# First 1024 tokens in another order: two channel groups over both token groups, x's tiles 4 to 7 loaded and transposed ahead

## The chip, the cores and the metric

The kernel runs on the 8 cores of one Trainium2 chip, one batch element per core. Every core runs the same program on its own 2048 tokens. The time is the device time of the slowest core, in microseconds.

## What is computed

A decoder block. Two mixers read the same RMS-normalised input (16 learned meta tokens are put ahead of the 2048 tokens and dropped again), their outputs share one output projection, and a SwiGLU feed-forward follows:

```
xn = rms_norm([meta, x])
b_gate, c_gate, h_a, glu_val, glu_gate = split(xn @ w_in)        # 512 channels each
y_a = b_gate * causal_depthwise_conv(c_gate * h_a, conv_a_w)      # width 3
g   = glu_val * sigmoid(glu_gate)
z   = causal_depthwise_conv(g, conv_b_w) + conv_b_bias            # width 31
y_b = silu(layer_norm(z))
h   = x + rms_norm(concat(y_a, y_b) @ w_out)
out = h + rms_norm((silu(hn @ w_gate) * (hn @ w_up)) @ w_down),   hn = rms_norm(h)
```

The change concerns only the first part: the normalisation and transposition of x, and g and z.

## The kernel before

Each engine has its own hand-written program; semaphores tie them together, and each engine runs its program strictly in the order written. So the order of the lines is the order of the work, and a wait on one engine holds up all that stands behind it there.

**x.** Sixteen tiles of 128 tokens (numbered 1 to 16 as n; tile 0 are the meta tokens). SyncE loads them into 8 slots (`load_x`, L324). ScalarE squares and sums a tile (`x_sq`) and makes its reciprocal root by Ln and Exp (`x_rs`); VectorE scales it (`x_norm`, L849), TensorE transposes it in eight matmuls (`x_tr`, L407) into bank 4 or 5, and VectorE copies the bank into xnT (`x_copy`, L859). Tiles 1 to 4 are done one by one ahead of everything; the others in groups of four (t = 1, 2, 3) at places of the main loop given by `X_AT`. A transpose waits until its bank has been copied: `x_tr(n)` waits for the copy of n - 2.

**Units.** The second mixer works in 16 units of 128 channels (cc) by 512 tokens (tg), in the order cc first: unit m is cc = m % 4, tg = m // 4. For a unit TensorE makes two projections of eight matmuls each, the value half and the gate half (`glu_v`, `glu_g`, both in `proj`, L400); for tg = 0 the 16 meta tokens come along (L456). ScalarE takes the sigmoid of the gate half, VectorE multiplies (`glu`, L876). SyncE writes the product to DRAM (`write_g`, L347) and reads it back, shifted, in three copies (`read_g`, L358); GpSimd copies a fourth part (`copy_g`, L278). From these TensorE makes the conv of unit m - 3 (`conv`, 32 matmuls, L473) after unit m. ScalarE then takes the conv out with its bias and squares it (`conv_out`), and VectorE adds up sums for the LayerNorm (`ln_add`, L896 and L900; channel group 0 has none).

A value half may begin when the bank of two units before has been read by VectorE, and a token group when its tiles are in xnT:

```
def glu_v(m):
    if m >= 2:
        pe.wait_ge(s_glu, m - 1)
```

**Weights.** The eight chunks of the second mixer's projections (value and gate half of each channel group) are loaded by GpSimd's queue (`load_bchunk`, L231): the first at once, the second once x's tile 2 has landed, the others once tile 3 has. They share the DMA engines with x, and GpSimd builds the conv weights (L258) behind them.

**Afterwards** come the first mixer's units, with the LayerNorm applied between them in 16 pieces (`ln_pieces`), the output projection (L586) and the feed-forward (L400, L630).

**What keeps TensorE warm.** `keep_busy` puts filler matmuls behind the transposes of tiles 1 to 4 (L430).

Of the kernel before, what the change touches and what calls it, by code (L numbers as in the profile page):

```python
# [15 lines left out]
NG = S // 512  # L16
# [19 lines left out]
def build_nc():  # L36
# [156 lines left out]
    def bank_meta(cc, gate):  # L193
        return banks[6 + cc % 2][:, 16 * gate:16 * gate + NMETA]

# [11 lines left out]

    def adds(m):
        return 3 * (m // 4) + m % 4
# [12 lines left out]
    def pool_prog(pool):  # L222
# [22 lines left out]
        pool.wait_ge(d_x[2], 16)  # L245
        for j in range(2, 8):
            load_bchunk(j)

# [8 lines left out]
        for cc in range(4):  # L257
# [3 lines left out]
                               op=ALU.mult).then_inc(s_w4, 1)  # L261


        def copy_g(m):
            pool.wait_ge(s_glu, m + 1)
            if m == 0:
                pool.wait_ge(s_w4, 4)
            else:
                pool.wait_ge(s_gh, min(m, 12))
            if m < 4:  # L270
                pool.wait_ge(s_glum, m + 1)
                pool.wait_ge(s_zero, NRG)
            else:
                pool.wait_ge(s_bz, m - 3)
            for q in range(4):
                if 4 * m + q > 0:
                    pool.wait_ge(s_gc, 4 * m + q)
                pool.tensor_copy(g4[m % NRG][96:128, q, :],  # L278
                                 gt[m % NRG][32 * q:32 * q + 32, 18:18 + G4W]).then_inc(s_gc, 1)
            if m < 12:  # L280
                pool.wait_ge(d_gw[m % NRG], 16 * (m // 4 + 1))
                pool.wait_ge(s_gc, 4 * m + 4)
                pool.tensor_copy(gt[m % NRG][:, 15:GOFF], gt[m % NRG][:, 527:527 + 31]).then_inc(s_gh, 1)

# [38 lines left out]
    def sp_prog(sp):  # L323
# [16 lines left out]
        def write_g(m):  # L340
            cc, tg = m % 4, m // 4
            sp.wait_ge(s_glu, m + 1)
            if tg == 0:
                sp.wait_ge(s_glum, cc + 1)
                sp.wait_ge(s_zero, NRG)
            c0 = 0 if tg == 0 else GOFF
            sp.dma_start(out=gd[cc, :, c0 + 512 * tg:GOFF + 512 * (tg + 1)],  # L347
                         in_=gt[m % NRG][:, c0:GOFF + 512]).then_inc(d_gw[m % NRG], 16)


        def read_g(m):
            cc, tg = m % 4, m // 4
            sp.wait_ge(d_gw[m % NRG], 16 * (m // NRG + 1))
            if m >= NRG:
                sp.wait_ge(s_bz, m - NRG + 1)
            for s4 in range(3):
                u0 = 15 + tg * 512 + s4
                sp.dma_start(out=g4[m % NRG][32 * s4:32 * s4 + 32, :, :],  # L358
                             in_=gd[cc, :, u0:u0 + G4W].rearrange("(q c) u -> c q u", q=4)).then_inc(d_g4[m % NRG], 16)

        for m in range(NU):
            write_g(m)
            if m >= 1:
                read_g(m - 1)

            if m < 8:
                load_x(8 + m)
        read_g(NU - 1)
        sp.wait_ge(s_xn, NT + 1)
# [27 lines left out]
    def pe_prog(pe):  # L397
# [30 lines left out]
        def keep_busy(count):  # L428
            for _ in range(count):
                pe.matmul(banks[7][:, 0:128], ident_b[:, :], ident_b[:, :], start=True, stop=True)  # L430

        pe.wait_ge(s_ident, 2)
        keep_busy(24)
        x_tr(0)
        for n in range(1, 5):
            x_tr(n)
            keep_busy(8)


        def glu_v(m):  # L440
            if m >= 2:
                pe.wait_ge(s_glu, m - 1)
            else:
                pe.wait_ge(s_gain, 2)
            proj(banks[m % 2], wb[2 * (m % 4)], xnT, NMETA + m // 4 * 512, 512, s_bv)

        def glu_g(m):
            if m >= 2:
                pe.wait_ge(s_sig, m - 1)
            proj(banks[2 + m % 2], wb[2 * (m % 4) + 1], xnT, NMETA + m // 4 * 512, 512, s_bg)  # L450

# [9 lines left out]
        def conv(m):  # L461
            cc = m % 4
            pe.wait_ge(s_w4, cc + 1)
# [5 lines left out]
            else:  # L469
                pe.wait_ge(s_glum, 3 + m)  # L470
            for k in range(NM):
# [5 lines left out]
        for m in range(NU):  # L477
            cc, tg = m % 4, m // 4
# [39 lines left out]
        def ln_sums(tg):  # L518
            if tg == 0:
                pe.wait_ge(s_onesr, 1)  # L520
                pe.wait_ge(s_zb, 16)
                pe.wait_ge(s_sq, 16)
            pe.wait_ge(s_zs, 3 * tg + 3)
# [4 lines left out]
            pe.wait_ge(s_zz, 3 * tg + 3)  # L528
            if tg >= 1:
# [105 lines left out]
    def act_prog(act):  # L635
# [35 lines left out]
        x_rs(0, 1, 16, 1, NMETA)  # L671
        for n in range(1, 5):
            x_sq(n)
# [14 lines left out]
        def conv_out(m):  # L688
            cc, tg = m % 4, m // 4
            act.wait_ge(s_bz, m + 1)  # L690
# [11 lines left out]
        for m in range(NU):  # L702
            for t in range(1, NG):
                if m == X_AT[t]:
                    x_sq(4 * t + 1)
                    x_sq(4 * t + 2)
                if m == X_AT[t] + 1:
                    x_sq(4 * t + 3)
                    x_sq(4 * t + 4)
                    x_rs(4 + t, 4 * t + 5, 4 * t, 4, 128)  # L710
            if m < 4:
                glu_meta(m)
            glu(m)
            if m >= AHEAD:
# [111 lines left out]
    def dve_prog(dve):  # L826
# [37 lines left out]
        for n in range(2, 5):  # L864
            x_norm(n)
            x_copy(n - 1)
        x_copy(4)


        def glu(m):  # L870
            dve.wait_ge(s_sig, m + 1)
            dve.wait_ge(s_bv, m + 1)
            if m >= NRG:
                dve.wait_ge(d_gw[m % NRG], 16 * (m // NRG))
                dve.wait_ge(s_gh, m - 3)
            dve.tensor_tensor(out=gt[m % NRG][:, GOFF:GOFF + 512], in0=banks[m % 2][:, :], in1=tmpA[m % 2][:, :],  # L876
                              op=ALU.mult).then_inc(s_glu, 1)
# [242 lines left out]
```

## Time and profile before

| what | before |
|---|---|
| median of 3 runs, us | 739.16 (738.43 to 740.53) |
| the profiled execution, us | 736.11 |
| span of its slowest core (3), us | 734.5 |
| spans of the 8 cores, us | 733.7, 730.9, 732.6, 734.5, 728.5, 730.6, 733.7, 728.6 |
| TensorE busy on core 3 | 711.2 us, 97% of the span |
| VectorE, ScalarE, GpSimd busy | 40%, 32%, 21% |
| share of TensorE in the chain that ended last | 89% |

The span is the time from the first to the last instruction of a core; the execution's own time is 1.6 us longer. Times within a trace count from the span's start. A row of a timeline gives the start, the duration, the engine, the line, the operation and its tiles, and in square brackets how long the engine had been idle and whom it had waited for.

### The profile page before, as it was taken

What the parts mean: (1) busy time and instruction counts of PE and PEld (TensorE: products, weight loads), DVE (VectorE), ACT (ScalarE), POOL (GpSimd) and SP (SyncE); (2) the same over time, 40 slices, a digit from 0 to 9 for tenths busy, and PEclk for the clock granted to TensorE, in tenths of its full rate; (3) what the DMA queues carried; (4) which work ended last, traced back from release to release, by engine and by line L of the source; (5) the groups of instructions that cost most, each with busy time, mean ns of one, the idle gap of its engine ahead of it and who ended that gap; (6) DMA issues with size and microseconds to landing.
All of it is one profiled execution on the core that took longest, in us unless ns stands there. A gap on an engine that the chain in (4) does not pass through costs nothing.

```text
span 734.5 us, 11479 instructions; the slowest of 8 cores (728.5 to 734.5 us)
## 1 busy us (share of the span) xinstructions
PE 711.2 (97%) x3916; PEld 329.3 (45%) x3916; DVE 294.1 (40%) x487; ACT 235.8 (32%) x483; POOL 150.7 (21%) x247
## 2 busy tenths in 40 slices
PE   6979999999999999999999999999999999999996
PEld 4434444444444544444444444444444444444442
DVE  4347553489886872211211254432211221213332
ACT  5645533565446652111111153212111111112111
POOL 4765474001003322222221100000111111000000
PEclk9999999999999999999999999999999999999999
DMA  8976677056327999777674652213654545301111
GB/s 222 200 171 158 142 141 170 17 92 102 44 44 121 195 167 203 114 120 116 107 110 71 87 103 82 80 58 79 85 74 72 85 71 75 58 1 58 58 57 58
DMA packets 44827, 74.69 MB, mean 102 GB/s; under 512 B 12625, under 2 KB 20945, under 8 KB 44770
## 3 DMA queue, kind: packets, MB, share of 16 engines
q0 software_dynamic: 21600, 44.57, 38.4%
q1 hardware_dynamic: 23170, 29.38, 14.6%
q8 instruction: 33, 0.54, 0.3%
q14 instruction: 24, 0.20, 0.1%
HBM read 97.48 MB, written 10.53 MB: 147 GB/s over the span
## 4 chain that ended last, share of the span: by engine, by line
PE 89%; DVE 3%; DMA 3%; issue 2%; ACT 2%; DVEq 0%; SPq 0%; POOL 0%; ACTq 0%; POOLq 0%
PE bank L400 58%; PE bank L630 21%; PE bank L586 6%; PE bank L473 3%; DMA sb_w_out<-w_in 2%; DMA sb_y<-x 1%; DVE sb_xnT L859 1%; PE bank L407 1%; DVE sb_zb L849 1%; DVE sb_gt L876 0%; ACT sb_zb L658 0%; DVE sb_sq L959 0%; ACT sb_sq L698 0%; DVE sb_h L1033 0%; DVE sb_zs L896 0%
## 5 line engine op out<-in xcount | busy, mean ns | idle before, releaser
L400 PE MATMUL bank<-sb_xn2T,sb_wr 128*128 128x512 bf16 x1408 | 304.2, 379 | 0.0
L400 PEld LDWEIGHTS bank<-sb_xn2T,sb_wr 128*128 128x128 bf16 x1408 | 137.8, 98 | 166.1
L1062 DVE TENSOR_TENSOR sb_actb<-bank,sb_sring 128x512 bf16<-128x512 f32 x88 | 60.9, 692 | 238.1 <-PE bank L400 236.8
L630 PE MATMUL bank<-sb_w_down,sb_actb 128*128 128x512 bf16 x704 | 152.3, 379 | 0.0
L816 ACT ACTIVATE sb_sring<-bank 128x512 f32<-128x512 f32 x88 | 52.7, 599 | 243.0 <-PE bank L400 243.0
L630 PEld LDWEIGHTS bank<-sb_w_down,sb_actb 128*128 128x128 bf16 x704 | 68.9, 98 | 83.1
L400 PE MATMUL bank<-sb_xnT,sb_wr 128*128 128x512 bf16 (+1 forms) x448 | 85.9, 349 | 0.0
L227 POOL DMA_DIRECT2D sb_wr<-w_gate x44 | 23.2, 528 | 273.3 <-PE bank L400 273.3
L400 PE MATMUL bank<-sb_xnT,sb_w_out 128*128 128x512 bf16 x256 | 60.3, 387 | 3.3 <-DVE sb_xnT L859 3.3
L400 PEld LDWEIGHTS bank<-sb_xnT,sb_wr 128*128 128x128 bf16 x448 | 38.6, 97 | 46.5 <-issue 3.1
L586 PE MATMUL bank<-sb_w_out,sb_y 128*128 128x512 bf16 x256 | 56.9, 379 | 1.4 <-DVE sb_h L1033 1.4
L278 POOL COPY sb_g4mem<-sb_gt 32x540 bf16<-32x540 bf16 x64 | 51.6, 806 | 27.5 <-DVE sb_gt L876 10.4
L787 ACT ACTIVATE sb_sq_junk<-bank 128x512 bf16<-128x512 f32 x32 | 19.1, 598 | 108.0 <-PE bank L630 108.0
L400 PEld LDWEIGHTS bank<-sb_xnT,sb_w_out 128*128 128x128 bf16 x256 | 23.9, 99 | 35.0 <-issue 10.5
L586 PEld LDWEIGHTS bank<-sb_w_out,sb_y 128*128 128x128 bf16 x256 | 24.6, 98 | 29.9 <-issue 1.8
L227 POOL DMA_DIRECT2D sb_wr<-w_up x44 | 23.2, 528 | 65.9 <-PE bank L400 64.2
L1005 DVE TENSOR_TENSOR sb_t_tok<-bank,sb_gain_b 128x512 f32<-128x512 f32 x32 | 22.0, 687 | 28.6 <-ACT sb_sq_junk L787 28.6
L473 PE MATMUL bank<-sb_g4mem,sb_w 128*32 128x512 bf16 x512 | 30.6, 380 | 1.7 <-DMA sb_g4mem<-gd 0.9
L1012 DVE TENSOR_TENSOR sb_stats<-sb_stats 128x1 f32<-128x1 f32 x16 | 2.5, 159 | 60.8 <-ACT sb_sq_junk L787 60.8
L1021 DVE SCALAR_TENSOR_TENSOR sb_h<-sb_t_tok,sb_stats,sb_h 128x512 f32<-128x512 f32 x32 | 22.6, 749 | 3.1 <-DVE sb_stats L1016 3.1
L308 POOL DMA_DIRECT2D sb_h<-x x16 | 13.9, 870 | 46.0 <-DVE sb_h L1033 46.0
L1033 DVE SCALAR_TENSOR_TENSOR sb_h<-bank,sb_stats,sb_gain_b 128x512 f32<-128x512 f32 x32 | 22.6, 746 | 1.7
(97 smaller groups left out, 471.3 us busy)
## 6 DMA issues: line engine op xcount, KB each, us to landing
sb_wr<-w_gate POOLq DMA_DIRECT2D x44, 256.0 KB, 3.5
sb_wr<-w_up POOLq DMA_DIRECT2D x44, 256.0 KB, 4.5
sb_y<-x SPq DMA_DIRECT2D x16, 512.0 KB, 7.5
sb_h<-x POOLq DMA_DIRECT2D x16, 512.0 KB, 7.2
out<-sb_h SPq DMA_DIRECT2D x15, 512.0 KB, 2.6
sb_g4mem<-gd SPq DMA_DIRECT2D x48, 135.0 KB, 4.3
sb_w_down<-w_down POOLq DMA_DIRECT2D x22, 256.0 KB, 6.8
sb_wr<-w_in POOLq DMA_DIRECT2D x12, 256.0 KB, 5.1
```

Of the source, the lines that this page charges most:

```text
L227: pool.dma_start(out=wring[n % NWR][:, :, :].rearrange("p k e -> p (k e)"), in_=chunks[n][0]).then_inc(d_w[n % NWR], 16)
L278: pool.tensor_copy(g4[m % NRG][96:128, q, :], gt[m % NRG][32 * q:32 * q + 32, 18:18 + G4W]).then_inc(s_gc, 1)
L400: mm = pe.matmul(bank[:, 0:ncol], w[:, k, :], src[:, k, col0:col0 + ncol], start=(k == 0), stop=(k == KD - 1))
L473: mm = pe.matmul(banks[6 + m % 2][32 * q:32 * q + 32, :], w4[:, 4 * cc + q, k, :], g4[m % NRG][:, q, 4 * k:4 * k + 512], start=(k == 0), s ...
L586: mm = pe.matmul(banks[2 * (i % 3) + dh][:, :], y[:, k, i * 128:(i + 1) * 128], w_out[:, k, dh * 512:(dh + 1) * 512], start=(k == 0), stop ...
L630: mm = pe.matmul(banks[bank_d(g) + dh][:, :], actb[:, f, j * 128:(j + 1) * 128], w_down[:, f, dh * 512:(dh + 1) * 512], start=(f == 0), st ...
L787: act.activation(out=dst[:, dh * 512:(dh + 1) * 512], in_=banks[bank0 + dh][:, :], func=AF.Square, accum_out=scol(SH + 2 * i + dh)).then_i ...
L816: act.activation(out=sring[n % 2][:, :], in_=bank_a(n)[:, :], func=AF.Silu).then_inc(s_silu, 1)
L1005: dve.tensor_tensor(out=t1_tok[:, cols], in0=banks[bank0 + dh][:, :], in1=gain_b[:, cols], op=ALU.mult).then_inc(s_post, 1)
L1021: dve.scalar_tensor_tensor(out=h[:, i, cols], in0=t1_tok[:, cols], scalar=scol(G_RS + i), in1=h[:, i, cols], op0=ALU.mult, op1=ALU.add).th ...
L1033: dve.scalar_tensor_tensor(out=dst[:, dh * 512:(dh + 1) * 512], in0=banks[bank0 + dh][:, :], scalar=scol(RS + i), in1=gain_b[:, dh * 512:( ...
L1062: dve.tensor_tensor(out=actb[:, f, t2 * 512:(t2 + 1) * 512], in0=bank_u(n)[:, :], in1=sring[n % 2][:, :], op=ALU.mult).then_inc(s_act, 1)
```

## The change

The 16 units get an explicit order. The first eight now go over channel groups 0 and 1 for both token groups, then over 2 and 3 for both; the last eight stay. All that counted units by m % 4 and m // 4 now looks them up. The meta tokens' products get banks of their own (6, 7, 4, 5). x's tiles 5 to 8 (the second token group) are squared, normalised and transposed ahead of the main loop on ScalarE and VectorE, and on TensorE between units 1 and 2, with filler between them. Their loads are issued when tile 3 has landed, before it was tile 2, and chunks 4 to 7 wait for tile 7 and stand behind the conv weights. Of the two later groups of tiles, the squares come behind the unit's sigmoid, the four copies ahead of the product of unit X_AT + 3, and the transposes around the value half of unit X_AT + 3 (units 7 and 11). LayerNorm's pieces are spread over 11 units, before it was 12. Reads of the conv's data come one unit earlier from unit 8 on.

```diff
+    UNITS = [(0, 0), (1, 0), (0, 1), (1, 1), (2, 0), (3, 0), (2, 1), (3, 1)] + [(m % 4, m // 4) for m in range(8, 16)]
-    X_AT = {1: 1, 2: 4, 3: 8}
+    X_AT = {2: 4, 3: 8}
-        return range(max(0, (m - 4) * 16 // 12), max(0, (m - 3) * 16 // 12))
+        return range(min(16, max(0, (m - 4) * 16 // 11)), min(16, max(0, (m - 3) * 16 // 11)))
...
         pool.wait_ge(d_x[2], 16)
-        for j in range(2, 8):
-            load_bchunk(j)
+        load_bchunk(2)
+        load_bchunk(3)
...
+        pool.wait_ge(d_x[6], 16)
+        for j in range(4, 8):
+            load_bchunk(j)
...
-        sp.wait_ge(d_x[1], 16)
+        sp.wait_ge(d_x[2], 16)
         for i in range(4, 8):
             load_x(i)
...
         for m in range(NU):
-            cc, tg = m % 4, m // 4
+            cc, tg = UNITS[m]
+            if m == 2:
+
+                for n in range(5, 9):
+                    pe.wait_ge(s_xT, n - 1)
+                    keep_busy(8, banks[4 + n % 2])
+                    x_tr(n)
             if cc == 0:
                 pe.wait_ge(s_xT, 4 * tg + 5)
+            for t in range(2, NG):
+                if m == X_AT[t] + 3:
+                    x_tr(4 * t + 1)
+                    x_tr(4 * t + 2)
...
             glu_v(m)
+            for t in range(2, NG):
+                if m == X_AT[t] + 3:
+                    x_tr(4 * t + 3)
+                    x_tr(4 * t + 4)
...
             glu_g(m)
-            for t in range(1, NG):
-                if m == X_AT[t] + 2:
-                    x_tr(4 * t + 1)
-                    x_tr(4 * t + 2)
-                if m == X_AT[t] + 3 and t >= 2:
-                    x_tr(4 * t + 3)
-                    x_tr(4 * t + 4)
             if m >= AHEAD:
                 conv(m - AHEAD)
-            if m == X_AT[1] + 2:
-                x_tr(7)
-                x_tr(8)
...
         x_sq(0)
         x_rs(0, 1, 16, 1, NMETA)
-        for n in range(1, 5):
+        for n in range(1, 9):
             x_sq(n)
             x_rs(n, n + 1, n - 1, 1, 128)
...
+        x_norm(5)
         x_copy(4)
+        x_norm(6)
+        x_norm(7)
+        x_copy(5)
+        x_copy(6)
+        x_norm(8)
+        x_copy(7)
+        x_copy(8)
...
         for m in range(NU):
-            for t in range(1, NG):
+            for t in range(2, NG):
+                if m == X_AT[t] + 3:
+                    for n in range(4 * t + 1, 4 * t + 5):
+                        x_copy(n)
+            if UNITS[m][1] == 0:
+                glu_meta(UNITS[m][0])
+            glu(m)
+            for t in range(2, NG):
                 if m == X_AT[t] + 1:
                     x_norm(4 * t + 1)
                     x_norm(4 * t + 2)
...
+                if m == X_AT[t] + 2:
                     x_norm(4 * t + 3)
                     x_norm(4 * t + 4)
```

How it stands on TensorE behind unit 1 (L400 and L412 are halves of a unit, L456 and L471 the meta tokens, L407 and L419 transposes, L430 and L445 filler, L473 and L488 a conv). Before, from the gate half of unit 3:

```order
L400 MATMUL bank3<-sb_xnT,sb_w_out 128x512 x8
L407 MATMUL bank5<-sb_ident_b,sb_xn0 128x128 x8
L407 MATMUL bank4<-sb_ident_b,sb_xn1 128x128 x8
L473 MATMUL bank6<-sb_g4mem,sb_w4 32x512 x32
L407 MATMUL bank5<-sb_ident_b,sb_zb 128x128 x8
L407 MATMUL bank4<-sb_ident_b,sb_zb 128x128 x8
L400 MATMUL bank0<-sb_xnT,sb_w_out 128x512 x8
L400 MATMUL bank2<-sb_xnT,sb_w_out 128x512 x8
```

Now, from the gate half of unit 1:

```order
L412 MATMUL bank3<-sb_xnT,sb_w_out 128x512 x8
L445 MATMUL bank5<-sb_ident_b 128x128 x8
L419 MATMUL bank5<-sb_ident_b,sb_xn0 128x128 x8
L445 MATMUL bank4<-sb_ident_b 128x128 x8
L419 MATMUL bank4<-sb_ident_b,sb_xn1 128x128 x8
L445 MATMUL bank5<-sb_ident_b 128x128 x8
L419 MATMUL bank5<-sb_ident_b,sb_zb 128x128 x8
L445 MATMUL bank4<-sb_ident_b 128x128 x8
L419 MATMUL bank4<-sb_ident_b,sb_zb 128x128 x8
L412 MATMUL bank0<-sb_xnT,sb_w_out 128x512 x8
```

The four transposes stood behind four units and around the first conv; they stand behind two units, all in one place.

The same engine at the third group of tiles, behind conv 3 in the new order (unit 7):

```order
L488 MATMUL bank7<-sb_g4mem,sb_w4 32x512 x32
L419 MATMUL bank5<-sb_ident_b,sb_xn0 128x128 x8
L419 MATMUL bank4<-sb_ident_b,sb_xn1 128x128 x8
L412 MATMUL bank1<-sb_xnT,sb_w_out 128x512 x8
L419 MATMUL bank5<-sb_ident_b,sb_zb 128x128 x8
L419 MATMUL bank4<-sb_ident_b,sb_zb 128x128 x8
```

Before, the two pairs stood behind unit 6 and behind unit 7; now one stands ahead of unit 7 and one between its halves.

VectorE there, before, from the product of unit 5 (L876 products, L849 norms, L896 and L900 sums, L859 copies):

```order
L849 SCALAR_TENSOR_TENSOR sb_xn<-sb_y,sb_stats,sb_gain_a 128x1024 x2
L876 TENSOR_TENSOR sb_gt<-bank,sb_tmpA 128x512
L849 SCALAR_TENSOR_TENSOR sb_zb<-sb_y,sb_stats,sb_gain_a 128x1024 x2
L896 TENSOR_TENSOR sb_zs<-sb_zs,sb_zb 128x512
L900 TENSOR_TENSOR sb_zz<-sb_zz,sb_sq 128x512
L876 TENSOR_TENSOR sb_gt<-bank,sb_tmpA 128x512
L859 COPY sb_xnT<-bank 128x8x128 x2
```

Now, from the product of unit 5 (L904 products, L868 norms, L924 and L928 sums, L878 copies):

```order
L904 TENSOR_TENSOR sb_gt<-bank,sb_tmpA 128x512
L868 SCALAR_TENSOR_TENSOR sb_xn<-sb_y,sb_stats,sb_gain_a 128x1024 x2
L904 TENSOR_TENSOR sb_gt<-bank,sb_tmpA 128x512
L868 SCALAR_TENSOR_TENSOR sb_zb<-sb_y,sb_stats,sb_gain_a 128x1024 x2
L924 TENSOR_TENSOR sb_zs<-sb_zb 128x512
L928 TENSOR_TENSOR sb_zz<-sb_zz,sb_sq 128x512
L878 COPY sb_xnT<-bank 128x8x128 x4
L904 TENSOR_TENSOR sb_gt<-bank,sb_tmpA 128x512
```

The second pair of norms moved behind the product of unit 6, and all four copies are together, behind the sums and ahead of the product of unit 7.

## Rows read from the trace of the kernel before

**Rows 1.** Waits of TensorE, 0 to 200 us: total, times, longest.

```profile
PE bank L400 <- DVE sb_xnT L859: 3.3, 3, 1.1
```

**Rows 2.** Timeline of TensorE, core 3: start, duration, work.

```profile
19.42 0.34 PE L456 MATMUL bank<-sb_xnT,sb_w_out 128*128 128x16 bf16 x8 [0.61 <-DVE sb_xnT L859]
...
32.12 0.35 PE L456 MATMUL bank<-sb_xnT,sb_w_out 128*128 128x16 bf16 x8
...
35.98 1.20 PE L407 MATMUL bank<-sb_ident_b,sb_xn 128*128 128x128 bf16 x16
38.11 1.91 PE L473 MATMUL bank<-sb_g4mem,sb_w 128*32 128x512 bf16 x32 [0.94 <-DMA sb_g4mem<-gd]
...
43.98 5.30 PE L400 MATMUL bank<-sb_xnT,sb_w_out 128*128 128x512 bf16 x16 [1.13 <-DVE sb_xnT L859]
49.21 1.91 PE L473 MATMUL bank<-sb_g4mem,sb_w 128*32 128x512 bf16 x32
51.06 3.63 PE L400 MATMUL bank<-sb_xnT,sb_w_out 128*128 128x512 bf16 x16
54.61 1.91 PE L473 MATMUL bank<-sb_g4mem,sb_w 128*32 128x512 bf16 x32
...
70.24 3.61 PE L400 MATMUL bank<-sb_xnT,sb_w_out 128*128 128x512 bf16 x16 [1.08 <-DVE sb_xnT L859]
...
97.67 3.61 PE L400 MATMUL bank<-sb_xnT,sb_w_out 128*128 128x512 bf16 x16 [1.09 <-DVE sb_xnT L859]
```

**Rows 3.** TensorE by stretches, core 3: stretch, busy, granted clock, DMA share, GB/s.

```profile
44.00:46.00 2.00, 2.00 (x5) 0.52 1.03 259
```

**Rows 4.** Spans and mean granted clocks of two cores.

```profile
core 3: 734.5 us, clock 0.997
...
core 7: 728.6 us, clock 0.999
```

**Rows 5.** Timeline of TensorE, core 7.

```profile
19.72 0.35 PE L456 MATMUL bank<-sb_xnT,sb_w_out 128*128 128x16 bf16 x8 [0.61 <-DVE sb_xnT L859]
...
92.23 1.02 PE L400 MATMUL bank<-sb_xnT,sb_w_out 128*128 128x512 bf16 x4 [1.08 <-DVE sb_xnT L859]
```

**Rows 6.** Issue and landing of x's eighth tile, window 11.4 to 12, core 3.

```profile
L327 SPq DMA_DIRECT2D sb_y<-x x1: 541/541/541, 11.4 to 11.4; - x1
...
DMA to landing us min/median/max: 14.6/14.6/14.6
```

**Rows 7.** Timeline of ScalarE, core 3.

```profile
30.26 1.06 ACT L658 ACTIVATE sb_zb<-sb_y 128x1024 bf16<-128x1024 f32 x1
...
31.49 1.28 ACT L664 ACT_TABLE_LOAD   x1
32.78 0.21 ACT L664 ACTIVATE sb_stats<-sb_stats 128x4 f32<-128x4 f32 x1
...
34.68 0.59 ACT L681 ACTIVATE sb_tmpA<-bank 128x512 f32<-128x512 f32 x1
```

**Rows 8.** Timeline of VectorE, core 3.

```profile
59.83 2.85 DVE L849 SCALAR_TENSOR_TENSOR sb_zb<-sb_y,sb_stats,sb_gain_a 128x1024 bf16<-128x1024 f32 x2
62.60 1.11 DVE L896 TENSOR_TENSOR sb_zs<-sb_zs,sb_zb 128x512 f32<-128x512 f32 x1
...
68.71 1.27 DVE L859 COPY sb_xnT<-bank 128x1024 bf16<-128x1024 bf16 x2
...
76.60 0.69 DVE L896 TENSOR_TENSOR sb_zs<-sb_zb 128x512 f32<-128x512 f32 x1 [0.99 <-ACT sb_zb L691]
```

**Rows 9.** DMA issues (size, median us to landing) and SyncE's queue in time, core 3.

```profile
gd<-sb_gt SPq DMA_DIRECT2D x4, 139.5 KB, 4.6
...
25.19 0.33 SPq L347 DMA_DIRECT2D gd<-sb_gt  x1
...
32.92 1.29 SPq L358 DMA_DIRECT2D sb_g4mem<-gd  x3
```

**Rows 10.** Timeline of TensorE, core 3, the output projection's fourth token tile.

```profile
224.24 12.03 PE L586 MATMUL bank<-sb_w_out,sb_y 128*128 128x512 bf16 x55 [1.37 <-DVE sb_h L1033]
```

More of the change, by code:

```diff
@@ L193, in bank_meta @@
     def bank_meta(cc, gate):
-        return banks[6 + cc % 2][:, 16 * gate:16 * gate + NMETA]
+        return banks[(6, 7, 4, 5)[cc]][:, 16 * gate:16 * gate + NMETA]
     def bank_a(n):
@@ L204, in bank_d @@
         return (2, 4, 0)[g % 8 % 3] if g < 8 else (0, 4, 2)[g % 8 % 3]
+    UNITS = [(0, 0), (1, 0), (0, 1), (1, 1), (2, 0), (3, 0), (2, 1), (3, 1)] + [(m % 4, m // 4) for m in range(8, 16)]
     def adds(m):
-        return 3 * (m // 4) + m % 4
-    X_AT = {1: 1, 2: 4, 3: 8}
+        return sum(1 for cc, _ in UNITS[:m + 1] if cc >= 1)
+    X_AT = {2: 4, 3: 8}
     def ln_pieces(m):
-        return range(max(0, (m - 4) * 16 // 12), max(0, (m - 3) * 16 // 12))
+        return range(min(16, max(0, (m - 4) * 16 // 11)), min(16, max(0, (m - 3) * 16 // 11)))
     def chunk_landed(eng, n):
@@ L269, in copy_g @@
                 pool.wait_ge(s_gh, min(m, 12))
-            if m < 4:
-                pool.wait_ge(s_glum, m + 1)
+            if tg == 0:
+                pool.wait_ge(s_glum, cc + 1)
                 pool.wait_ge(s_zero, NRG)
-            else:
-                pool.wait_ge(s_bz, m - 3)
+            if m >= NRG:
+                pool.wait_ge(s_bz, m - NRG + 1)
             for q in range(4):
@@ L340, in write_g @@
         def write_g(m):
-            cc, tg = m % 4, m // 4
+            cc, tg = UNITS[m]
             sp.wait_ge(s_glu, m + 1)
@@ L347, in write_g @@
             sp.dma_start(out=gd[cc, :, c0 + 512 * tg:GOFF + 512 * (tg + 1)],
-                         in_=gt[m % NRG][:, c0:GOFF + 512]).then_inc(d_gw[m % NRG], 16)
+                         in_=gt[cc][:, c0:GOFF + 512]).then_inc(d_gw[cc], 16)
         def read_g(m):
-            cc, tg = m % 4, m // 4
-            sp.wait_ge(d_gw[m % NRG], 16 * (m // NRG + 1))
+            cc, tg = UNITS[m]
+            sp.wait_ge(d_gw[cc], 16 * (tg + 1))
             if m >= NRG:
@@ L362, in sp_prog @@
             write_g(m)
-            if m >= 1:
+            if 1 <= m <= 8:
                 read_g(m - 1)
+            if m >= 8:
+                read_g(m)
             if m < 8:
                 load_x(8 + m)
-        read_g(NU - 1)
         sp.wait_ge(s_xn, NT + 1)
@@ L419, in x_tr @@
             pe.wait_ge(s_xn, n + 1)
+            if n in (9, 10):
+                pe.wait_ge(s_glum, 4)
             if n >= 2:
@@ L425, in x_tr, with keep_busy @@
                 transpose_tile(banks[4 + n % 2], xn_x[(n - 1) % 4], 128, s_xtr)
-        def keep_busy(count):
+        def keep_busy(count, bank):
             for _ in range(count):
-                pe.matmul(banks[7][:, 0:128], ident_b[:, :], ident_b[:, :], start=True, stop=True)
+                pe.matmul(bank[:, 0:128], ident_b[:, :], ident_b[:, :], start=True, stop=True)
         pe.wait_ge(s_ident, 2)
-        keep_busy(24)
+        keep_busy(24, banks[7])
         x_tr(0)
@@ L436, in pe_prog @@
             x_tr(n)
-            keep_busy(8)
+            keep_busy(8, banks[7])
         def glu_v(m):
@@ L444, in glu_v @@
                 pe.wait_ge(s_gain, 2)
-            proj(banks[m % 2], wb[2 * (m % 4)], xnT, NMETA + m // 4 * 512, 512, s_bv)
+            cc, tg = UNITS[m]
+            proj(banks[m % 2], wb[2 * cc], xnT, NMETA + tg * 512, 512, s_bv)
         def glu_g(m):
@@ L461, in conv @@
         def conv(m):
-            cc = m % 4
+            cc = UNITS[m][0]
             pe.wait_ge(s_w4, cc + 1)
@@ L469, in conv @@
             else:
-                pe.wait_ge(s_glum, 3 + m)
+                pe.wait_ge(s_glum, 1 + m)
             for k in range(NM):
@@ L522, in ln_sums @@
                 pe.wait_ge(s_sq, 16)
-            pe.wait_ge(s_zs, 3 * tg + 3)
+            pe.wait_ge(s_zs, adds(UNITS.index((3, tg))))
             if tg >= 1:
@@ L688, in conv_out @@
         def conv_out(m):
-            cc, tg = m % 4, m // 4
+            cc, tg = UNITS[m]
             act.wait_ge(s_bz, m + 1)
@@ L872, in glu @@
             dve.wait_ge(s_bv, m + 1)
[L873 to L876, printed above, removed]
+            cc, tg = UNITS[m]
+            if tg >= 1:
+                dve.wait_ge(d_gw[cc], 16 * tg)
+                dve.wait_ge(s_gh, UNITS.index((cc, tg - 1)) + 1)
+            dve.tensor_tensor(out=gt[cc][:, GOFF:GOFF + 512], in0=banks[m % 2][:, :], in1=tmpA[m % 2][:, :],
                               op=ALU.mult).then_inc(s_glu, 1)
@@ L886, in ln_add @@
         def ln_add(m):
-            cc, tg = m % 4, m // 4
+            cc, tg = UNITS[m]
             if cc == 0:
@@ L903, in dve_prog @@
         for m in range(NU):
-            for t in range(1, NG):
+            for t in range(2, NG):
+                if m == X_AT[t] + 3:
+                    for n in range(4 * t + 1, 4 * t + 5):
+                        x_copy(n)
+            if UNITS[m][1] == 0:
+                glu_meta(UNITS[m][0])
+            glu(m)
+            for t in range(2, NG):
                 if m == X_AT[t] + 1:
```

43 lines of the change are left out of this document (14 added, 29 removed).

## The prediction

> **What bounds the kernel now.** I first read the chain of work that ended last and the list of waits. TensorE carries nearly the whole chain, so a change pays or costs only by what TensorE has to wait. Most of that waiting lies in the first 100 us, and its largest single heading there is projections waiting for the copies of the transposed x, three times, 3.3 us [rows 1]. Then TensorE's timeline: the first unit starts at 19.42; four units with their meta tokens take 3.86 us each (32.12 to 35.98); the two pairs of transposes, the first conv and the waits between them run from 35.98 to 43.98; later a unit takes 3.55 us (51.06 to 54.61) and a conv 1.85 (49.21 to 51.06). Unit 8 starts at 70.24, unit 12 at 97.67 [rows 2]. The stretch from 43.98 to 49.21 should be 3.55 us and is 5.23: the granted clock fell there, to a mean of 0.52 in 44 to 46, so 1.7 us were lost to the clock after a stretch in which TensorE had mostly waited [rows 3].
>
> The core profiled is the slowest, 734.5 us; core 7 takes 728.6 [rows 4]. Core 7 goes from its first unit (19.72) to unit 12 (92.23) in 72.5 us, core 3 in 78.25 [rows 5, 2]. So core 3 carries some 5.7 us of disturbance (the clock above all) that core 7 doesn't. That matters below: what the change costs must be added to an undisturbed core, and the disturbances of the slowest one set on top again.
>
> **The change, step by step, in core 3's clock.**
>
> *Chunks 4 to 7 behind x tile 6, x's tiles 4 to 7 ahead.* The last of the eight tiles was issued at 11.4 and landed 14.6 us later, at 26.0 [rows 6]. The same bytes stand before it now (chunks 1 to 3 and tiles 4 to 7), so I leave it at 26.0. The first two units need chunks 0 to 3 alone, and may gain the 0.7 us that core 3 waited for chunks; I count that gain as zero to 0.7 and have it in the start times below.
>
> *Transposes 5 to 8 before unit 2.* TensorE ends units 0 and 1 at 19.42 + 2 x 3.86 = 27.1. It then does filler, transpose 5, filler, transpose 6 (to 28.9), each about 0.45. Transpose 7 shares its bank with 5 and waits for VectorE's copy of 5 (0.6 us a copy [rows 8]): done at 30.0. On VectorE the order is copies 5 and 6 (to 29.8), then norm 8 (1.28), so that transpose 8 can start at 31.2 and ends at 31.8. ScalarE's part of norm 8 is done at 26.0 + 1.25 + 0.5 = 27.8 [rows 7], which is early enough by 2 us. Copies 7 and 8 end at 32.6, the meta product and the first gated product (0.17 + 0.7) at 33.3, and unit 2, which needs the bank that this product frees and the copies, starts at 33.6. From 27.1 that is 6.5 us, of which the four transposes are 2.0: **4.5 us of waiting**, filled in part by the filler. The first product, which was made while TensorE still worked on unit 1, is now behind all eight norms.
>
> *The first conv.* Its data go through DRAM: written once the first product exists, read back, then convolved. In the trace the write is issued at 25.19, the read at 32.92, and the conv starts at 38.11 [rows 9, 2]: 7.7 us for the write in a crowded DMA and 5.2 for the read. Now the write is issued at 33.5. Bounds: 7.7 again gives 46.4; the median of the four issues of this kind, 4.6 [rows 9], gives 43.3; data that are there in time cost nothing. The chunks are nearly through by then, so I take 43.0. TensorE is ready at 33.6 + 2 x 3.55 = 40.7: **2.3 us of waiting** (0 to 5.7).
>
> *Transposes 9 to 12 around unit 7's first half.* From 43.0: conv 0, unit 4 (3.86), conv 1, unit 5 (3.86), conv 2, unit 6, conv 3: TensorE is at 61.7, and unit 5's gate was done at 54.4. ScalarE then does sigmoid 5 (0.6), two squares (2.5), a table load (1.28), Ln and Exp (0.5), conv 2's two passes (1.2), a table load (1.28) and sigmoid 6 (0.6) [rows 7]: 62.4. VectorE does norms 9 and 10 from 59.4 to 61.9, product 6 to 63.2, norms 11 and 12 (2.5 to 2.85) to 65.9, the two LayerNorm sums of unit 3 (0.6 + 1.1) to 67.5, and only then copy 9, to 68.2 [rows 8]. TensorE has transposes 9 and 10 (to 62.6) and the first half of unit 7 behind it at 64.4, and transpose 11 needs the bank of 9: it waits until 68.4, **4.0 us**. In the kernel before, these transposes stood behind whole units, and only the 1.08 us before 70.24 was left of it. The rest of unit 7 and conv 4 end at 73.1.
>
> *Transposes 13 to 16 around unit 11's first half.* Three units and convs (16.2 us) end at 89.3, two transposes and half a unit at 92.0. On VectorE the same chain has one pair of sums more, since unit 6 too is summed now: Exp at 87.0, norms to 89.7, sums (2.1) to 91.8, product 10 to 92.4, norms to 95.0, sums to 96.7, copy 13 to 97.2. **5.4 us of waiting**, to 97.4. Unit 12 starts at 102.1.
>
> *Against the trace.* Core 3 had 97.67; +4.5. But core 7 took 72.5 from its first unit to unit 12, and the new sum is 102.1 - 19.4 = 82.7: **+10.2 us**. On core 3 most of the difference is already eaten by its disturbances.
>
> *LayerNorm's pieces over 11 units.* At the end of the mixer the last unit has no piece behind it. In the trace the last two pieces stand on VectorE and ScalarE ahead of the output projection's first norm, and the projection waits 1.37 us for that norm at 224.24 [rows 10]. Two pieces, each two passes of 0.7 us on VectorE, are 2.8 us, more than the wait: **-1.4 us**. In return units with two pieces come more often, five of eleven rather than four of twelve; TensorE runs a unit ahead of VectorE there, so I cost that at nothing; if the cover fails it gives the 1.4 back.
>
> **Sum.** On an undisturbed core +10.2 - 1.4 = +8.8: core 7 would be at 728.6 + 8.8 = 737.4. The slowest core had 734.5. What it has on top of an undisturbed one was 5.9; a late x tile hides inside the new waits at 92 to 97, the early clash on the DMA rings is smaller, but a fallen clock (1.7 a time) is more likely. I take 3.3 on top: 740.7, which is +6.2 over 734.5. The profiled execution took 736.11 us in all, 3.0 under the median 739.16; with the same distance the median comes to **745.4 us**, +0.8%.
>
> For the table loads the row's 1.28 us is used, behind which the next instruction starts at once [rows 7]. The Trainium skill (ScalarE: Activation LUTs, "What ACT_TABLE_LOAD costs") gives about 1.38 us of drain on top of such a load, 2.66 in all; by that figure each of the two chains, with two loads, would end 2.8 us later and the time would be about 751. The trace shows no such gap.
>
> **The rivals.**
> - *Long waits drop the clock at each place* (chance 0.15). For: a drop stands in the trace right after a stretch of waits. Against: core 7 waited there nearly as long and kept its clock at full. The new waits of 4.0 and 5.4 are the longest behind the first unit; at 1.7 each, and one more near 43, the slowest core is at 737.4 + 5.1 + 3 = 745.5, the median about 750. The Trainium skill (TensorE: Matmul & The Clock Gate, "HAM oscillation") says that waits between bursts put the array back to half clock; by that rule this rival is the likely one, and core 7's trace speaks against taking it as certain.
> - *No change within 0.3%* (0.08). The copies 9 and 13 come before the sums have run: if VectorE's norms overlapped more, and each of the two waits were 1.5 rather than 4.0 and 5.4, the sum would be +2.4 on core 7, and 740 the median.
> - *Faster* (0.07). One mechanism: transposes 11 and 15 find their bank free when TensorE comes (the scalar part of the norms done a unit earlier). Then 9.4 us go, an undisturbed core is at -0.6, and the removed waits at 70 and 98 and fewer drops leave the slowest near 732: 737. It decides where both waits together are under about 1 us. Against it stands the order on VectorE, in which copy 9 cannot pass the norms and sums.
> - *The forecast* (0.70), 742 to 748.
>
> About 0.3% is what a measurement of this kernel can tell from no change, so "slower" begins at 741.4. **Chances:** faster 0.07, same 0.08, slower 0.85. **Range:** 741.5 to 749.5, from core 7's sum with hardly a disturbance to one with two drops.
>
> **What would show it.** On TensorE: unit 2 at 33 to 34; conv 0 behind a wait for its data near 43; a wait for VectorE's copy between the two halves of unit 7, near 64 to 68, and of unit 11, near 92 to 97; no wait at units 8 and 12; none near 224. Any one of the two copy waits under 2 us would make the step wrong, and the total comes down with it. If x's tile 7 landed past 28, the first step grows by as much as it is late.

## The result and the profile after

The changed kernel takes 754.89 us (median of 6 runs), against 737.83 for the kernel before beside it: a ratio of 1.0224, interval 1.0194 to 1.0255. It is 2.2% slower; forecast was 0.8%. The direction was right, the size not: 754.89 lies above the range. One of the six runs took 847.95 us, with one die at a lower clock; this ratio and those below leave such slow runs out. The profiled execution's slowest core is again core 3, with 752.9 us; no core is under 746.3. Core 7, which had been one of the two fastest, is now at 751.8 [rows 4].

Waits of TensorE on core 3 over the whole span (total, times, longest):

```profile
PE bank L419 <- DVE sb_xnT L878: 9.1, 2, 4.8
PE bank L471 <- DVE sb_xnT L878: 6.1, 1, 6.1
...
PE bank L488 <- POOL sb_g4mem L288: 2.3, 1, 2.3
PE bank L412 <- DVE sb_gt L904: 1.6, 1, 1.6
```

The first row holds the two waits inside units 7 and 11, which the forecast had as 4.0 and 5.4. The second was not in it at all: one wait of 6.1 us ahead of the meta tokens' projection (L471), that is, ahead of the first unit. The three waits for copies ahead of a projection [rows 1] are gone. TensorE in time, core 3, to be laid beside [rows 2]:

```profile
27.66 0.36 PE L471 MATMUL bank<-sb_xnT,sb_w_out 128*128 128x16 bf16 x8 [6.13 <-DVE sb_xnT L878]
27.88 3.57 PE L412 MATMUL bank<-sb_xnT,sb_w_out 128*128 128x512 bf16 x8
...
38.01 0.61 PE L445 MATMUL bank<-sb_ident_b 128*128 128x128 bf16 x8
...
44.43 7.07 PE L412 MATMUL bank<-sb_xnT,sb_w_out 128*128 128x512 bf16 x32 [1.62 <-DVE sb_gt L904]
53.77 3.56 PE L488 MATMUL bank<-sb_g4mem,sb_w 128*32 128x512 bf16 x32 [2.28 <-POOL sb_g4mem L288]
57.26 0.36 PE L471 MATMUL bank<-sb_xnT,sb_w_out 128*128 128x16 bf16 x8
...
81.64 1.86 PE L419 MATMUL bank<-sb_ident_b,sb_zb 128*128 128x128 bf16 x16 [4.28 <-DVE sb_xnT L878]
83.30 2.53 PE L412 MATMUL bank<-sb_xnT,sb_w_out 128*128 128x512 bf16 x8
85.76 1.91 PE L488 MATMUL bank<-sb_g4mem,sb_w 128*32 128x512 bf16 x32
...
112.33 1.86 PE L419 MATMUL bank<-sb_ident_b,sb_zb 128*128 128x128 bf16 x16 [4.82 <-DVE sb_xnT L878]
113.99 2.55 PE L412 MATMUL bank<-sb_xnT,sb_w_out 128*128 128x512 bf16 x8
116.47 1.91 PE L488 MATMUL bank<-sb_g4mem,sb_w 128*32 128x512 bf16 x32
118.31 3.63 PE L412 MATMUL bank<-sb_xnT,sb_w_out 128*128 128x512 bf16 x16
```

Two things are to be seen. The first unit starts at 27.66, not at 19.42. And behind each long wait on this core TensorE is slow: half a unit takes 3.57 us in place of 1.89, conv 0 3.56 in place of 1.91. The stretches show why (stretch, busy, granted clock, DMA share, GB/s):

```profile
28.00:34.00 6.00, 6.00 (x26) 0.55 0.57 75
34.00:38.00 4.00, 4.00 (x34) 1.00 1.01 150
...
53.00:57.00 4.00, 3.23 (x32) 0.61 1.05 296
57.00:70.00 13.00, 13.00 (x138) 0.99 0.64 187
77.00:86.00 9.00, 4.72 (x34) 0.81 0.42 119
...
112.00:117.00 5.00, 4.67 (x36) 0.67 0.31 79
120.00:733.00 613.00, 613.00 (x3105) 1.00 0.52 91
```

In 28 to 34 and 53 to 57 the mean granted clock is 0.55 and 0.61, near its lower level (0.5, which is 1.2 GHz). The two stretches with the waits for copies lie between the levels, at 0.81 and 0.67: only a part of each is slow. The rest shown is at the upper level. From 120 us on TensorE of core 3 is busy without a gap: the whole loss is ahead of that.

Who holds the first unit is on VectorE (core 3):

```profile
20.14 0.68 DVE L878 COPY sb_xnT<-bank 128x1024 bf16<-128x1024 bf16 x1
24.01 2.79 DVE L868 SCALAR_TENSOR_TENSOR sb_xn<-sb_y,sb_stats,sb_gain_a 128x1024 bf16<-128x1024 f32 x1 [3.19 <-ACT sb_stats L686]
26.73 0.68 DVE L878 COPY sb_xnT<-bank 128x1024 bf16<-128x1024 bf16 x1
```

and one step further back, on ScalarE:

```profile
22.11 1.06 ACT L677 ACTIVATE sb_zb<-sb_y 128x1024 bf16<-128x1024 f32 x1 [3.50 <-DMA sb_y<-x]
```

Copy 3 ends at 20.8. Copy 4, which the first unit needs, could follow at once, since its transpose was done at 21.1; but the norm of tile 5 stands ahead of it in the program, waits for ScalarE, and ScalarE waits for tile 5 to land. Copy 4 runs at 26.73. The norm itself took 2.79 us, where the norms ahead of it took 1.3; that adds 1.5 us to the hold, and no run shows why. In the diff ahead of the prediction the line stands in plain sight: `x_norm(5)` above `x_copy(4)`.

### The profile page after: what moved, and what is told of

It reads as the page before. It is cut to its first block, busy times and chain, and to the rows that moved or that the text cites. A ratio compares the mean times of both kernels' runs of the same rounds, so it can differ in the third digit from the quotient of the medians.

```text
span 752.9 us, 11556 instructions; the slowest of 8 cores (746.3 to 752.9 us)
## 1 busy us (share of the span) xinstructions
PE 717.7 (95%) x3948; PEld 333.0 (44%) x3948; DVE 297.0 (39%) x487; ACT 234.1 (31%) x487; POOL 149.7 (20%) x247
## 4 chain that ended last, share of the span: by engine, by line
PE 91%; DMA 3%; DVE 2%; issue 2%; ACT 1%; POOL 0%; SPq 0%; DVEq 0%; ACTq 0%; POOLq 0%
PE bank L412 58%; PE bank L649 20%; PE bank L605 7%; PE bank L488 4%; DMA sb_y<-x 3%; PE bank L419 1%; DVE sb_zb L868 1%; DMA gd<-sb_gt 1%; ACT sb_zb L677 0%; POOL sb_g4mem L288 0%; DVE sb_xnT L878 0%; PE bank L471 0%; DVE sb_xn L868 0%; ACT L683 0%; DVE sb_zz L928 0%
## 5 line engine op out<-in xcount | busy, mean ns | idle before, releaser
L412 PE MATMUL bank<-sb_xn2T,sb_wr 128*128 128x512 bf16 x1408 | 304.2, 379 | 0.0
L412 PEld LDWEIGHTS bank<-sb_xn2T,sb_wr 128*128 128x128 bf16 x1408 | 137.8, 98 | 166.1
L412 PE MATMUL bank<-sb_xnT,sb_wr 128*128 128x512 bf16 (+1 forms) x448 | 85.9, 349 | 0.0
L412 PE MATMUL bank<-sb_xnT,sb_w_out 128*128 128x512 bf16 x256 | 62.6, 397 | 1.6 <-DVE sb_gt L904 1.6
L412 PEld LDWEIGHTS bank<-sb_xnT,sb_wr 128*128 128x128 bf16 x448 | 38.6, 97 | 46.5 <-issue 3.1
L288 POOL COPY sb_g4mem<-sb_gt 32x540 bf16<-32x540 bf16 x64 | 48.4, 757 | 44.6 <-PE bank L488 18.5
L412 PEld LDWEIGHTS bank<-sb_xnT,sb_w_out 128*128 128x128 bf16 x256 | 24.5, 101 | 33.0 <-issue 9.8
L488 PE MATMUL bank<-sb_g4mem,sb_w 128*32 128x512 bf16 x512 | 32.2, 395 | 2.3 <-POOL sb_g4mem L288 2.3
L700 ACT ACTIVATE sb_tmpA<-bank 128x512 f32<-128x512 f32 x16 | 9.6, 597 | 51.9 <-PE bank L412 51.9
```

The costliest lines, as they stand in the source:

```text
L288: pool.tensor_copy(g4[m % NRG][96:128, q, :], gt[cc][32 * q:32 * q + 32, 18:18 + G4W]).then_inc(s_gc, 1)
L412: mm = pe.matmul(bank[:, 0:ncol], w[:, k, :], src[:, k, col0:col0 + ncol], start=(k == 0), stop=(k == KD - 1))
L488: mm = pe.matmul(banks[6 + m % 2][32 * q:32 * q + 32, :], w4[:, 4 * cc + q, k, :], g4[m % NRG][:, q, 4 * k:4 * k + 512], start=(k == 0), s ...
```

## The experiments

Each ratio is that to the kernel before run beside it; the medians of before in the three batches were 737.4, 736.0 and 737.0 us, so ratios are compared, and 0.1% is 0.74 us. The changed kernel is at 1.0224.

**Copy of tile 4 first.** One exchange on VectorE:

```diff
-        x_norm(5)
         x_copy(4)
+        x_norm(5)
```

> One exchange on VectorE: the copy of x tile 4 ahead of the norm of tile 5, all else as in the changed kernel. Theory A (the first unit starts late because the copy of tile 4 stands behind a norm that waits for tile 5 to land): the wait ahead of the first unit (2.4 to 6.6 us by core) falls under 1 us, the fall of the clock in the first units goes with it, and the time falls from 754.9 by 5 to 7 us, to about 748 to 750. Theory B (x's tiles themselves come later since their loads are issued later, and the start waits for data in any order): the wait stays at 3 us or more and the time within 1.5 us of 754.9.

Measured: 748.47 us, ratio 1.0153 (1.0117 to 1.0188). The first unit of the slowest core:

```profile
19.36 0.34 PE L471 MATMUL bank<-sb_xnT,sb_w_out 128*128 128x16 bf16 x8 [0.61 <-DVE sb_xnT L878]
```

It starts between 19.25 and 20.67 on all eight cores, against 22.89 to 27.66 (medians 19.7 and 25.6). With the copy in front, the landing of tile 5 no longer bears on the first unit. By the ratios the exchange gives back 0.7%, some 5 us (interval 1.8 to 8.7); theory A. Not all slow stretches went with it: units 2 and 3 together take 8.4 to 8.8 us in place of 7.07 on three of the eight cores, and conv 0 3.1 to 3.6 in place of 1.91 on three others.

**The later groups at the old places.** Squares ahead of the sigmoid, norms around the product, two copies and two transposes at a time, behind whole units. TensorE's part of the edit (ScalarE and VectorE have theirs):

```diff
-            for t in range(2, NG):
-                if m == X_AT[t] + 3:
-                    x_tr(4 * t + 1)
-                    x_tr(4 * t + 2)
...
             glu_v(m)
-            for t in range(2, NG):
-                if m == X_AT[t] + 3:
-                    x_tr(4 * t + 3)
-                    x_tr(4 * t + 4)
...
             glu_g(m)
+            for t in range(2, NG):
+                if m == X_AT[t] + 2:
+                    x_tr(4 * t + 1)
+                    x_tr(4 * t + 2)
+                if m == X_AT[t] + 3:
+                    x_tr(4 * t + 3)
+                    x_tr(4 * t + 4)
```

> The changed kernel with the two later groups of x's tiles (9 to 12, 13 to 16) squared, normalised, transposed and copied at the places of the kernel before (transposes behind whole units, two copies at a time). Theory A (the two waits for copies inside units 7 and 11 cost 9.1 us and some 2.8 us of clock behind them, against some 3 us of waits in the old places): 754.9 falls by 8 to 9, to about 746. Theory B (TensorE is held by the late start of everything, and the waits would come back elsewhere, at units 8 and 12): under 4 us gained.

Measured: 743.19 us, ratio 1.0082 (1.0058 to 1.0106): 1.4% or 10.5 us back (interval 7.6 to 13.4). Units 8 and 12 of the slowest core, core 4:

```profile
76.59 3.61 PE L412 MATMUL bank<-sb_xnT,sb_w_out 128*128 128x512 bf16 x16 [0.47 <-DVE sb_xnT L877]
...
101.17 3.61 PE L412 MATMUL bank<-sb_xnT,sb_w_out 128*128 128x512 bf16 x16 [0.99 <-DVE sb_xnT L877]
```

In place of 4.3 and 4.8 us there are 0.5 and 1.0, and no slow half unit behind them. The two waits' difference (7.6, between core 3 there and core 4 here) and the clock behind them (2.8, below) make 10.4; theory A.

**Both.** The two edits above together.

> Both edits: the copy of tile 4 ahead of the norm of tile 5, and the later groups at the old places. If the two causes are independent, the gains add: about 754.9 - 6 - 8.5 = 740.4, still 2 to 3 us over the kernel before, because the four transposes between units 1 and 2 (4.5 us of waiting) and the first conv (2.3 us) remain. Rival: the first group's early transposes pay once the rest is mended, and it comes out under the kernel before (737.8).

Measured: 738.12 us, ratio 1.0003 (0.9984 to 1.0022). The two gains add: 0.71% and 1.42% against 2.21%. It is level with the kernel before, and not the 2 to 3 us over it that I had expected; it holds the pieces' gain (below), so something in the rest of the change still costs. One part can be seen. On five of the eight cores units 2 and 3 run slow, behind the wait for the first product, as on the slowest, core 0:

```profile
36.46 8.54 PE L412 MATMUL bank<-sb_xnT,sb_w_out 128*128 128x512 bf16 x31 [1.84 <-DVE sb_gt L903]
```

On two other cores the same two units take the full-speed 7.07 us behind a wait of 1.62.

**Filler at the waits.**

```diff
-            keep_busy(8, banks[7])
+            keep_busy(8 if n < 4 else 112, banks[7])
...
+            if m == 0:
+                pe.wait_ge(s_glum, 1)
+                keep_busy(36, banks[6])
...
                 if m == X_AT[t] + 3:
+                    pe.wait_ge(s_sig, m - 1)
+                    keep_busy(72, banks[2 + m % 2])
                     x_tr(4 * t + 3)
```

> The changed kernel with more filler on TensorE: 112 small matmuls (6 us) ahead of the first unit, 36 (1.9 us) ahead of conv 0, 72 (3.8 us) ahead of transposes 11 and 15; the filler writes banks that nobody reads at that time. Theory A (about 7 us of the loss is the halved clock behind the long waits): granted clock full from the first unit on, the waits stay about as long as filler plus wait together, time about 748 to 750. Theory B (the waits alone are the loss, the clock costs little): within 2 us of 754.9, or slower by filler that outlasts a wait.

Measured: 748.43 us, ratio 1.0158 (1.0127 to 1.0189), 0.66% or 4.9 us (interval 1.6 to 8.1) less than the changed kernel, though no wait is taken away: the first unit starts at 24.3 to 27.5 on the eight cores, where it had been 22.9 to 27.7. On three cores (0, 6 and 7) the filler even outlasted the wait: on core 6 copy 4 was done at 24.4 and the unit started at 26.47, behind the filler. So the gain is net of that. The slowest core, core 6, at the first unit and around the two waits for copies:

```profile
20.17 6.46 PE L445 MATMUL bank<-sb_ident_b 128*128 128x128 bf16 x112
26.47 0.35 PE L471 MATMUL bank<-sb_xnT,sb_w_out 128*128 128x16 bf16 x8
...
73.05 4.18 PE L445 MATMUL bank<-sb_ident_b 128*128 128x128 bf16 x72
...
77.53 1.20 PE L419 MATMUL bank<-sb_ident_b,sb_zb 128*128 128x128 bf16 x16 [0.29 <-DVE sb_xnT L883]
...
101.59 4.18 PE L445 MATMUL bank<-sb_ident_b 128*128 128x128 bf16 x72
...
106.57 1.21 PE L419 MATMUL bank<-sb_ident_b,sb_zb 128*128 128x128 bf16 x16 [0.80 <-DVE sb_xnT L883]
```

The two waits for copies are as long as they were, now filled, and the two transposes of eight matmuls each take 1.20 where they took 1.86. The mean granted clocks of the cores are 0.993 to 0.999, against 0.980 to 0.988. So taking away part of the slow stretches was worth about 5 us, with the waits left in place; theory A. It isn't all of it: on cores 1, 3 and 6 units 2 and 3, behind a wait of 1.6 to 1.9 us, still ran at a lowered clock (8.48 us on core 6 for what takes 7.07 in the row at 44.43 above).

**LayerNorm's pieces alone, in the kernel before.**

```diff
-        return range(max(0, (m - 4) * 16 // 12), max(0, (m - 3) * 16 // 12))
+        return range(min(16, max(0, (m - 4) * 16 // 11)), min(16, max(0, (m - 3) * 16 // 11)))
```

> The kernel before with one edit alone: LayerNorm's pieces over 11 units rather than 12. Theory A (the last unit's two pieces hold up the output projection's first norm): the wait of 1.4 us ahead of the fourth token tile goes on every core, and the time falls by about 1.4 us (0.2%). Theory B (VectorE's denser pieces hold up the mixer's units): new waits in 120 to 210 us, no gain or a loss.

Measured: 734.08 us, ratio 0.9976 (0.9966 to 0.9986): 1.8 us faster. TensorE waits for nothing from 200 to 260 us on its slowest core, where there were 1.4 us [rows 10]. This part of the change is a gain, and together with the ratio of "both" it gives what all the rest that is left in "both" costs (the order of the units, the first group's early place, the gates of loads and chunks): 1.0003 - 0.9976 = 0.27%, 2.0 us, with an interval of about 1.6 us to each side. These parts were not taken one by one.

**Two transposes earlier.** From "both", transposes 5 and 6 between units 0 and 1, and on VectorE copy 5 ahead of norm 7:

```diff
-            if m == 2:
+            if m in (1, 2):
...
-                for n in range(5, 9):
+                for n in range(3 + 2 * m, 5 + 2 * m):
```

> The kernel with both edits (copy of tile 4 first, later groups at the old places), and transposes 5 and 6 with their filler moved between units 0 and 1, only 7 and 8 left behind unit 1; on VectorE copy 5 ahead of norm 7. Theory A (the wait between units 1 and 2 is the serial chain of transposes and copies after unit 1): that wait falls by 1 to 2 us, and the time by as much below 738.1, to 736 to 737. Theory B (norm 8 and the landing of the last tile set it, at unit 1's end or later): no change within 0.5 us.

Measured: 737.90 us, ratio 1.0022 (1.0007 to 1.0037). No gain. On its slowest core, core 6:

```profile
24.84 0.61 PE L419 MATMUL bank<-sb_ident_b,sb_xn 128*128 128x128 bf16 x8 [0.46 <-DVE sb_xn L867]
27.69 0.61 PE L419 MATMUL bank<-sb_ident_b,sb_xn 128*128 128x128 bf16 x8 [1.79 <-DVE sb_xn L867]
37.15 7.07 PE L412 MATMUL bank<-sb_xnT,sb_w_out 128*128 128x512 bf16 x32 [1.62 <-DVE sb_gt L903]
```

Transpose 6 now waits for the norm of its tile and holds unit 1 up; what was taken off behind unit 1 was put ahead of it. The wait of 1.62 for the first product is untouched. The time is theory B's, but what set it was the norm of tile 6, not that of tile 8. Not tried: norm 8 ahead of copies 5 and 6. On core 3 of the changed kernel ScalarE had its part ready at 30.7, and norm 8 ran at 40.67, behind copies that waited for TensorE.

**The loads' gate.** From "both", and from the changed kernel:

```diff
-        sp.wait_ge(d_x[2], 16)
+        sp.wait_ge(d_x[1], 16)
         for i in range(4, 8):
             load_x(i)
```

> The kernel with both edits, and x's tiles 4 to 7 issued once the second tile has landed, as in the kernel before, rather than the third; chunks 4 to 7 stay behind. Theory A (the later gate only moves the tiles, and chunks 2 and 3 are needed at the same time): within 1 us of 738.1. Rival (the later gate is itself a cost, since the last tile sets transpose 8): 1 to 2 us faster.

> The changed kernel with the same gate alone: x's tiles 4 to 7 issued once the second tile has landed. In the changed kernel the first unit waits for the norm of tile 5. Theory A (that norm waits for the landing of tile 5, which the gate delays): the wait ahead of the first unit shrinks by the earlier issue, about 2 us, and the time by 2 to 3, to 752 to 753. Rival (the tiles share the rings with the chunks, and land no sooner): within 1 us of 754.9.

Measured: from "both" 739.98 us, ratio 1.0031 (1.0014 to 1.0048); from the changed kernel 750.41 us, ratio 1.0202 (1.0188 to 1.0217). Against their own kernels (1.0003 and 1.0224) that is 0.28% more, with an interval of some 0.26% to each side, and 0.22% less, with some 0.34%. The second is not shown, and the first, at the edge of its interval, is left open. In the changed kernel, though, the two profiled executions show what the gate does to the start, as theory A had it: with the earlier gate the wait ahead of the first unit is 1.8 to 4.1 us on the eight cores (2.4 to 6.6 without), and the unit starts at a median of 22.4 in place of 25.6. So the late start had two parts that act together: copy 4 stands behind the norm of tile 5, and tile 5 is loaded later than before. Mending the order alone takes the whole delay away, mending the gate alone some 3 us of it.

**Filler in the two best.** The kernel before with the pieces over 11 units gets the filler shown here; "both" gets 44 small matmuls ahead of conv 0, at the place that had 36 above.

```diff
+            if m == AHEAD:
+                pe.wait_ge(s_sig, 3)
+                keep_busy(18, 2)
             if m >= AHEAD:
                 conv(m - AHEAD)
             if m == X_AT[1] + 2:
+                keep_busy(30, 2)
                 x_tr(7)
                 x_tr(8)
+                keep_busy(20, 2)
```

> The kernel before with LayerNorm's pieces over 11 units, and filler on TensorE where it waits around the first conv: 18 small matmuls ahead of conv 0, 30 ahead of transposes 7 and 8, 20 behind them. Theory A (the clock falls on some cores behind those waits and the slowest core is one of them): clock full on all cores until the end, the slowest core 1.5 to 3 us faster than with the pieces alone, ratio to the kernel before 0.993 to 0.996. Theory B (the slowest core is set by late loads): ratio 0.9976 as with the pieces alone, or worse by filler that outlasts a wait.

> The kernel with both edits (copy of tile 4 first, later groups at the old places), with 44 small matmuls of filler (2.3 us) ahead of conv 0. Theory A (the conv's wait drops the clock on some cores): ratio to the kernel before falls from 1.0003 to 0.996 to 0.999. Theory B (it does not, or seldom): 1.000 to 1.002.

Measured: 735.15 us, ratio 0.9974 (0.9963 to 0.9985), and 738.41 us, ratio 1.0011 (0.9996 to 1.0026). Neither differs from its kernel without filler (0.9976, 1.0003). In the first the clock had not been what set the slowest core: that is core 7, with a mean clock of 0.999 and three waits for chunks:

```profile
25.13 0.34 PE L456 MATMUL bank<-sb_xnT,sb_w_out 128*128 128x16 bf16 x8 [1.07 <-DMA sb_w_out<-w_in]
28.10 0.34 PE L456 MATMUL bank<-sb_xnT,sb_w_out 128*128 128x16 bf16 x8 [0.88 <-DMA sb_w_out<-w_in]
37.50 0.34 PE L456 MATMUL bank<-sb_xnT,sb_w_out 128*128 128x16 bf16 x8 [1.38 <-DMA sb_w_out<-w_in]
```

In the second the clock isn't cleared, for the filler came too late. It stands ahead of conv 0, behind units 2 and 3, and there the slowest core, core 6, lost 1.7 us:

```profile
36.24 8.75 PE L412 MATMUL bank<-sb_xnT,sb_w_out 128*128 128x512 bf16 x32 [1.62 <-DVE sb_gt L906]
```

Core 7, the second slowest, shows the same. More filler ahead of unit 2 was not tried, so how much of the 2.0 us left in "both" is the clock stays open.

The best version is the kernel before with the pieces alone, a quarter of a per cent under it.

## Why the prediction was wrong

**The step that failed: "TensorE ends units 0 and 1 at 19.42 + 2 x 3.86 = 27.1".** It took the start of the first unit over from the kernel before. Copy 4 had been costed as something that follows its transpose; the change put a wait on it, and what is queued behind the waiting norm on VectorE is precisely what the first unit waits for. I gave VectorE's order for copies 5 to 8, and did not ask the same of copy 4. Medians over the cores: 20.1 before, 25.6 now, 5.5 us; one exchange of lines gives it back. The later gate of the loads, which I had costed at nothing, makes the hold longer (by some 3 us, by the profiles of the gate experiment).

**The term that was mis-sized: the clock.** The forecast had 3.3 us on top of an undisturbed core for all disturbances, and the rival with three falls at 1.7 each had a chance of 0.15. Core 3 by its rows: the first two units take 38.01 - 27.66 = 10.35 in place of 7.72 (2.6 us), conv 0 57.26 - 53.77 = 3.49 in place of 1.85 (1.6), two transposes, half a unit 85.76 - 81.64 = 4.12 in place of 2.7 (1.4), and 116.47 - 112.33 = 4.14 likewise (1.4): 7.0 us in all. It isn't a matter of one unlucky core: the mean clocks of all eight are 0.980 to 0.988. The filler experiment shows it from the other side, with 4.9 us.

The trace agrees with the rule named with that rival, that waits between bursts put the array back to half clock (the Trainium skill, TensorE: Matmul & The Clock Gate, "HAM oscillation"), where the waits are long: ahead of the first unit (2.4 to 6.6 us) and inside units 7 and 11 (4.0 to 4.8 us) all eight cores are slow behind the wait. For shorter waits the length alone doesn't tell. Conv 0 is slow behind 2.3, 3.1 and 3.3 us on cores 3, 5 and 2, and at full speed behind 2.7 and 3.0 us on cores 7 and 6; unit 2 is at full speed behind 1.6 to 1.8 us on all eight cores here, and slow on five in "both". In the kernel before, around the first conv, core 7 waited 3.6 us in three waits and kept its clock; core 3 waited 3.7 us and lost it. So core 7 was weak evidence against falls behind 4 us and more.

**The sum, closed.** The forecast for an undisturbed core was 737.4, built on core 7's start at 19.72. Core 3 started at 27.66, 7.9 later. From the first unit to unit 12 I had 82.7 us and core 3 took 118.31 - 27.66 = 90.65: 8.0 more, of which 7.0 are the clock. That makes 753.3, and its span is 752.9. So the slowest core came out 12.2 over the 740.7 forecast for it. The last step of the sum hid a part of that: I had added 4.7 us from this span to the median (739.16 less 734.5), and now the median is 2.0 over the span; the kernel before, with three more runs, has its median at 737.83. This is a sum over one trace; the experiments support its parts (some 5 us for the start with the clock of its own, 10.5 for the later groups with theirs).

**What held.** Between units 1 and 2: 6.5 us forecast, 44.43 - 38.01 = 6.4 measured. Conv 0: 2.3 forecast, 2.28 on core 3, 1.3 to 3.3 on the others; but it was released by GpSimd's copies on some cores and by the read on others, where I had named the read alone. Inside unit 7: 4.0 against 4.28; inside unit 11: 5.4 against 4.82 (one pair of sums took 0.7 us each where I took 1.05). The output projection's 1.4 us: gone, and confirmed alone with 1.8. No wait at units 8 and 12, as said. On core 3 the table load at 70.19 lasts 1.28 us and the next instruction starts at 71.49, so the row was the better price. The drain of about 1.38 us on top, which the prediction quotes from the Trainium skill (ScalarE: Activation LUTs, "What ACT_TABLE_LOAD costs"), does not appear there.

**The rivals.** "Faster" and "no change" rested on the two copy waits being near nothing; they were 9.1 us. Had I carried the clock rival as the likeliest, the forecast would have been 750; still short by the start.

## What to carry to other kernels

When work is hoisted ahead of a loop, walk each engine's new order from the first moved line on and ask of every wait what already stood behind it; the start time of the old trace is a result of the old order, not a given. Price a new wait of several microseconds on the matmul engine with the clock behind it: on the slowest core here four of them (2.3 to 6.1 us) cost 7 us on top of their own length. And take a change of several parts apart before judging it: one of these parts was a gain of 0.24%, hidden under a loss of 2.5%.

## What the runs showed of the hardware

- Filler without use made a kernel faster by 0.66%, since it stood in waits that existed anyway: with 72 small matmuls in a wait of 4 us the two transposes behind it took 1.20 us in place of 1.86. In two kernels with waits of 1 to 2.5 us filler changed nothing that could be measured; in one of them it stood behind the place where the clock fell.
- The same short wait did not always end the same way: behind 1.6 to 1.8 us ahead of unit 2, TensorE ran the next two units at full speed (7.07 us) on all eight cores of the changed kernel, and in 8.5 to 8.8 us on five of eight in "both". What decides it stays open.
- With the gate of the loads at the second tile, one core (core 5) held TensorE for 5.8 us ahead of a transpose, waiting for a norm, in one profiled execution; in the kernel before, which has the same gate, core 6's first unit started 3 us after the others'. Whether the gate causes it stays open.
